# Values projected last and turned among the first attention steps, convolution split in the sample steps, history loads behind x

## The diff under test

Three parts. (1) The input projection's units are reordered, so that the queries follow the keys and the values come last; the values' eviction moves into attention step 0 on VectorE, their transposes (TensorE) and copies (VectorE) into steps 0 to 4, the load of the samples' queries to step 5 and the output of the values to a sample step; the last query block is rotated beside the values' unit. The staging buffer of the queries moves to a buffer of its own, so its zeroing happens earlier. (2) The split of the normed convolution leaves GpSimd, where it stood right behind the scaling; the high part is now written by ScalarE and the low part by VectorE in six of the sample steps. (3) ScalarE issues the loads of the convolution history and of the key cache behind its work on x and not ahead of it.

```diff
+IN_ORDER = list(range(9)) + [10, 11, 12, 13, 9]
+IN_K, IN_Q, IN_V = 8, 9, 13
+V_STEPS = {0: (0,), 1: (1,), 2: (2,), 3: (3, 4), 4: (5,)}
...
-        qs = take(2, 4, CH)
+        take(2, 4, CH)
...
+        qs = kwm.rearrange("p a b -> p (a b)").rearrange("p (a b c) -> p a b c", a=2, b=4)
...
@@ GpSimd
-            def conv_split(i):
-                pool.wait_ge(ln_y, CT * (i + 1))
-                pool.wait_ge(block_done, B_OUT0)
-                hi, lo = [v[:, CT:2 * CT, tok(i)].rearrange("p j (m f) -> p j f m", f=PH) for v in (a_hi, a_lo)]
-                nc.gpsimd.tensor_scalar(hi, conv_tok(i), 1.0, 1.0, ALU.mult, ALU.mult).then_inc(ln_hi, 1)
-                pool.wait_ge(ln_hi, i + 1)
-                nc.gpsimd.tensor_tensor(lo, conv_tok(i), hi.bitcast(F32), ALU.subtract).then_inc(ln_lo, 1)
...
             single(U_OUT0 + 1, U_OUT0)
-            for i in range(NT):
-                conv_split(i)
...
@@ TensorE
+                turns = {11: {1: (AX_KROPE, 0), 2: (AX_KROPE, 1), 3: (AX_KROPE, 2),
+                              4: (AX_Q0, 0), 5: (AX_Q0, 1), 6: (AX_Q0, 2)},
+                         12: {1: (AX_Q1, 0), 2: (AX_Q1, 1), 3: (AX_Q1, 2),
+                              4: (AX_Q2, 0), 5: (AX_Q2, 1), 6: (AX_Q2, 2)},
+                         13: {2: (AX_Q3, 0), 3: (AX_Q3, 1), 4: (AX_Q3, 2)}}.get(u, {})
...
-                    if u == 13:
-                        rope(AX_Q3, i, 13, qT[:, 3, :])
+
+            def flip_v(g):
+
+                pe.wait_ge(evicted, IN_V + 1)
+                if g >= 2:
+                    pe.wait_ge(v_copied, g - 1)
+                for i in range(4):
+                    n, at = (P, CH * (4 * g + i)) if g < 4 else (TB, TP + TB * (4 * g - 16 + i))
+                    r = tr(psum[0:n, 3 + 2 * (g % 2), P * i:P * i + P], vT[:, at:at + n], ident)
+                r.then_inc(v_turned, 1)
...
@@ TensorE, attention step
+                if isinstance(c, int):
+                    for g in V_STEPS.get(2 * c + p, ()):
+                        flip_v(g)
+                    if 2 * c + p == 5:
+                        pe.wait_ge(v_copied, 6)
+
-            pe.wait_ge(evicted, B_OUT0)
+            pe.wait_ge(evicted, IN_V)
...
@@ VectorE
-            project(8, kT)
-            project(9, vT)
+            project(IN_K, kT)
             for j in range(CT):
                 dve.wait_ge(conv_out[j], 32)
-            project(10, qT[:, 0, :])
+            project(IN_Q, qT[:, 0, :])
+            dve.wait_ge(conv_sum, CT * NG)
+            project(IN_Q + 1, qT[:, 1, :])
+            V.memset(qs[:, :, :, :], 0.0).then_inc(stat_done, 1)
+            V.tensor_scalar(nsink, cols[:, C_SINK:C_SINK + 5], -1.0, None, ALU.mult).then_inc(stat_done, 1)
...
+            def copy_v(g):
+                dve.wait_ge(v_turned, g + 1)
+                n, dst = (P, v128[:, 4 * g:4 * g + 4, :]) if g < 4 else (TB, v16[0:TB, 4 * g - 16:4 * g - 12, :])
+                V.tensor_copy(dst, psum[0:n, 3 + 2 * (g % 2), :].rearrange("p (a b) -> p a b", a=4)).then_inc(v_copied, 1)
+
+            def conv_low(i):
+                dve.wait_ge(ln_hi, i + 1)
+                hi, lo = [v[:, CT:2 * CT, tok(i)].rearrange("p j (m f) -> p j f m", f=PH) for v in (a_hi, a_lo)]
+                V.tensor_tensor(lo, conv_tok(i), hi.bitcast(F32), ALU.subtract).then_inc(ln_lo, 1)
...
@@ VectorE, attention step
+                if isinstance(c, int):
+                    n = 2 * c + p
+                    if n == 0:
+                        project(IN_V, vT)
+                    for g in V_STEPS.get(n, ()):
+                        copy_v(g)
+                    if n == 5:
+                        V.memset(obs[:, :, :], 0.0)
+                        V.tensor_copy(qss.rearrange("p b (j t) -> p b j t", j=4),
+                                      qT[:, :, TP:T].rearrange("p j (b t) -> p b j t", t=TB)).then_inc(qss_done, 1)
+                    if n - 2 * NCH - 2 in (0, 2, 4):
+                        conv_low((n - 2 * NCH - 2) // 2)
...
@@ ScalarE, start
-            for j in range(CT):
-                dma(hst[:, j, :, HP - HIST:HP], t["conv_hist"][j]).then_inc(hist_in, 16)
-            dma(kc[:, :, 0:WIN], t["kcache"]).then_inc(cache_in, 16)
...
                 high_part(0, k)
                 square(0, k)
+            act.wait_ge(pads, 1)
+            for j in range(CT):
+                dma(hst[:, j, :, HP - HIST:HP], t["conv_hist"][j]).then_inc(hist_in, 16)
+            dma(kc[:, :, 0:WIN], t["kcache"]).then_inc(cache_in, 16)
...
@@ ScalarE, attention step
+            def conv_high(i):
+                act.wait_ge(ln_y, CT * NT)
+                act.wait_ge(block_done, B_OUT0)
+                A(a_hi[:, CT:2 * CT, tok(i)].rearrange("p j (m f) -> p j f m", f=PH), conv_tok(i), ACT.Copy)\
+                    .then_inc(ln_hi, 1)
...
+                i = 2 * c + p - 2 * NCH - 1 if isinstance(c, int) else -1
+                if i in (0, 2, 4):
+                    conv_high(i // 2)
+                if i == 1:
+                    act.wait_ge(evicted, IN_V + 1)
+                    dma(t["v_p"], vT[:, TP - WIN:TP]).then_inc(kv_out, 16)
+                    dma(t["v_s"], vT[:, TP:T]).then_inc(kv_out, 16)
```

More of the change, by code:

```diff
@@ L215, in build @@
         obs = take(2, P)
-        nsink = take(5)
         st = take(2, 16)
+        nsink = mid[:, 4 * T + 2 * NB * P:4 * T + 2 * NB * P + 5]
         lnsq = uy.rearrange("p a g n -> p (a g n)")[:, 0:SQ_SLOTS * TN].rearrange("p (a b) -> p a b", a=SQ_SLOTS)
@@ L293, in build @@
         gact_own = sem("gates_act_own")
+        v_turned, v_copied, qss_done = sem("v_turned"), sem("v_copied"), sem("qss_done")
         vc_in, v_old_out, act_step = sem("cached_values_in"), sem("v_old_out"), sem("act_step")
@@ L300, in build @@
         block = es.enter_context(nc.Block())
[L303 to L307, removed]
+        AX_R0, AX_KROPE, AX_Q0 = 0, 3, 6
+        AX_LN = AX_Q0 + NT
+        AX_Q1, AX_Q2 = AX_LN + NT, AX_LN + 2 * NT
+        AX_SQ = AX_Q2 + NT
+        AX_Q3 = AX_SQ + NT
         AX_R1 = AX_Q3 + NT
@@ L390, in load @@
                     sp.wait_ge(w_split, split)
-                sp.dma_start(w_raw[:, s, :], t["wall"][u]).then_inc(w_in[s], 16)
+                sp.dma_start(w_raw[:, s, :], t["wall"][IN_ORDER[u] if isinstance(u, int) and u < U_OUT0 else u])\
+                    .then_inc(w_in[s], 16)
             load(0, 0, None)
@@ L403, in _ @@
                     .then_inc(taps_in, 16)
-            with sp.Fori(1, N_UNITS // 2) as i:
+            for u in range(2, U_OUT0):
+                load(u, u % 2, u - 1)
+            with sp.Fori(U_OUT0 // 2, N_UNITS // 2) as i:
                 for s in range(2):
@@ L656, in rope @@
                 aux(n + i, [(0, TN, (mats[:, K_PERM, :], src[:, tok(i)], True, True))])
[L658 to L663, removed]
             def ln_sums(i):
@@ L674, in beside @@
             def beside(u):
-                def ready(k):
[L677 to L691, removed]
+                turns = {11: {1: (AX_KROPE, 0), 2: (AX_KROPE, 1), 3: (AX_KROPE, 2),
[3 more added lines that the diff above has]
+                         13: {2: (AX_Q3, 0), 3: (AX_Q3, 1), 4: (AX_Q3, 2)}}.get(u, {})
+                def ready(k):
+                    if u == 11 and k == 1:
+                        pe.wait_ge(conv_read, CT * NG // 2)
+                    if k in turns:
+                        n, i = turns[k]
+                        j = (AX_Q0, AX_Q1, AX_Q2, AX_Q3).index(n) if n != AX_KROPE else None
+                        rope(n, i, IN_K if j is None else IN_Q + j, kT if j is None else qT[:, j, :])
                 return ready
@@ L720, in scores @@
                     b = n - 2 * NCH
+                    pe.wait_ge(qss_done, 1)
                     pe.wait_ge(cache_in, 16)
@@ L727, in scores @@
                 else:
-                    pe.wait_ge(q_staged, n + 2)
+                    pe.wait_ge(q_staged, n + 1)
                     w = CH * (c + 1) if isinstance(c, int) and c < 2 else 3 * CH
@@ L755, in weigh @@
                 pe.wait_ge(pt_done, n + 1)
+                if isinstance(n, int) and n == 0:
+                    pe.wait_ge(v_copied, 1)
                 if not (isinstance(c, int) and (c < 2 or c >= NCH)):
@@ L1100, in _ @@
                 glu(j)
-            project(8, kT)
-            project(9, vT)
+            project(IN_K, kT)
             for j in range(CT):
                 dve.wait_ge(conv_out[j], 32)
-            project(10, qT[:, 0, :])
+            project(IN_Q, qT[:, 0, :])
[3 more added lines that the diff above has]
+            V.tensor_scalar(nsink, cols[:, C_SINK:C_SINK + 5], -1.0, None, ALU.mult).then_inc(stat_done, 1)
             dve.wait_ge(cs_tab_in, 32)
             rope(AX_KROPE, kT, 0)
[L1108 to L1111, removed]
+            rope(AX_Q0, qT[:, 0, :], 1)
             dve.wait_ge(cache_in, 16)
@@ L1114, in _ @@
             V.tensor_copy(kc[:, :, WIN:SK], sample(kT[:, TP:T], 0, TB)).then_inc(kc_done, 1)
-            project(11, qT[:, 1, :])
```

(19 more changed lines are left out.)

## The computation

```python
def even_mixer(hn, pos, conv_hist, kv_hist, w_in, sink, cw, cb, lng, lnb, w_out):
    z = hn @ w_in                                            # 1024 -> 1792
    q = partial_rope(z[..., :A_Q].reshape(bsz, t, A_HEADS, HEAD_DIM), pos)          # 8 heads of 64
    k = partial_rope(z[..., A_Q:A_Q + A_KV].reshape(bsz, t, A_KV_HEADS, HEAD_DIM), pos)   # 2 heads
    v = z[..., A_Q + A_KV:A_Q + 2 * A_KV].reshape(bsz, t, A_KV_HEADS, HEAD_DIM)
    glu_a, glu_g = jnp.split(z[..., A_Q + 2 * A_KV:], 2, axis=-1)
    u = glu_a * jax.nn.sigmoid(glu_g)                        # 512 channels
    # attention over the own chunk of 64 and the two before it, a learned sink per head;
    # the samples attend to 128 cached rows and their own 16
    o = swa_prompt(q, k, v, sink)        # or swa_sample(q, k_all, v_all, sink)
    u_ext = jnp.concatenate([conv_hist.astype(u.dtype), u], axis=1)
    c = jax.nn.silu(layernorm(causal_dwconv(u_ext, cw, cb), lng, lnb))             # width 31
    y = jnp.concatenate([o.reshape(bsz, t, A_Q), c], axis=-1) @ w_out
    return y, k_all[:, -WINDOW:], v_all[:, -WINDOW:], u_ext[:, -(CONV_W - 1):]
# then per layer: x = x + y; x = x + relu(rmsnorm(x) @ w1)**2 @ w2
```

## Baseline

| | |
|---|---|
| median of 3 runs | 2986.74 us (2985.76 to 2991.51) |
| profiled execution | 2985.22 us, its span 2983.4 us, mean granted TensorE clock 0.978 |
| TensorE matmul busy | 2825.3 us (95%) |
| VectorE, ScalarE, GpSimd busy | 1079.6, 530.3, 809.6 us |
| 0 to 42.8 us | TensorE busy 14.62 us |
| 42.8 to 285 us (projection units) | TensorE busy 240.75 of 242.2 us, clock 1.00 |
| 285 to 328.9 us (into attention, its first six steps) | TensorE busy 17.16, VectorE 34.88, GpSimd 25.62 of 43.9 us, clock 0.61 |
| 328.9 to 402.3 us (steady prompt steps) | TensorE busy 71.45 of 73.4 us, clock 1.00 |
| 402.3 to 430.5 us (sample steps) | TensorE busy 26.16 of 28.2 us, clock 0.74 |

### One profiled run, no edit

The page is one execution under the profiler, slowest core; times in us unless marked ns, Lnnn a source line. Parts: engine busy times, 40 slices in busy tenths (PEclk is TensorE's granted clock), DMA queues, the critical chain, the costliest instruction groups (busy, mean ns, idle before and its releaser), DMA issues.

```text
span 2983.4 us, 39878 instructions
## 1 busy us (share of the span) xinstructions
PE 2825.3 (95%) x15943; PEld 2725.7 (91%) x15943; DVE 1079.6 (36%) x1473; ACT 530.3 (18%) x934; POOL 809.6 (27%) x582
## 2 busy tenths in 40 slices
PE   6998799999999999998999999998999999999995
PEld 5996679999999999998989888888999999999995
DVE  5117752422212222246545463553422222222225
ACT  3112540300100010022221313141211000100111
POOL 2544102222222222222121131233223222322221
PEclk9999889999999999998999999999999999999998
DMA  5321011111111111121224141332111111111111
GB/s 172 72 58 35 0 64 43 36 43 42 42 42 42 35 49 42 42 91 52 39 72 65 50 82 51 82 105 101 37 36 47 40 40 42 42 42 42 42 43 64
DMA packets 106515, 161.57 MB, mean 54 GB/s; under 512 B 55497, under 2 KB 66761, under 8 KB 105657
## 3 DMA queue, kind: packets, MB, share of 16 engines
q1 hardware_dynamic: 32368, 100.72, 12.2%
q10 hardware_dynamic: 73784, 58.55, 6.7%
q0 software_dynamic: 272, 0.98, 0.1%
HBM read 130.45 MB, written 24.47 MB: 52 GB/s over the span
## 4 chain that ended last, share of the span: by engine, by line
PE 90%; DVE 6%; ACT 2%; issue 1%; ACTq 1%; DVEq 0%; POOL 0%
PE psum L560 72%; PE psum L856 4%; PE psum L649 2%; PE psum L771 1%; PE psum L585 1%; PE psum L900 1%; PE psum L930 1%; PE psum L936 1%; PE psum L890 1%; PE psum L731 1%; DVE h_lo L1029 1%; DVE mid L1026 1%; ACT mid L1501 1%; PE psum L749 1%; PE psum L870 1%
## 5 line engine op out<-in xcount | busy, mean ns | idle before, releaser
L560 PE MATMUL psum<-a_hi,w_hi 128*128 128x384 f32 x2808 | 653.5, 340 | 43.5 <-DVE a_lo L984 38.2
L421 POOL TENSOR_SCALAR w_hi<-w_raw 128x1024 fp32r<-128x1024 f32 x191 | 203.8, 1067 | 1800.8 <-PE psum L560 1574.2
L560 PE MATMUL psum<-a_lo,w_hi 128*128 128x384 f32 x2808 | 643.2, 337 | 0.0
L560 PE MATMUL psum<-a_hi,w_lo 128*128 128x384 f32 x2808 | 642.3, 336 | 0.0
L560 PEld LDWEIGHTS psum<-a_hi,w_hi 128*128 128x128 f32 x2808 | 504.7, 190 | 51.5 <-issue 39.8
L560 PEld LDWEIGHTS psum<-a_lo,w_hi 128*128 128x128 f32 x2808 | 505.8, 190 | 0.0
L560 PEld LDWEIGHTS psum<-a_hi,w_lo 128*128 128x128 f32 x2808 | 505.1, 189 | 0.0
L424 POOL TENSOR_TENSOR w_lo<-w_raw,w_hi 128x1024 fp32r<-128x1024 f32 x191 | 458.5, 2400 | 15.9
L1018 DVE TENSOR_TENSOR low<-psum,low 128x1152 f32<-128x1152 f32 x144 | 195.5, 1357 | 661.3 <-PE psum L560 661.2
L560 PE MATMUL psum<-h_hi,w_hi 128*128 128x384 f32 x1536 | 350.2, 335 | 7.9 <-DVE h_lo L1029 7.9
L560 PE MATMUL psum<-h_lo,w_hi 128*128 128x384 f32 x1536 | 348.7, 334 | 0.0
(11 more groups left out here) (219 smaller groups left out, 2358.4 us busy)
## 6 DMA issues: line engine op xcount, KB each, us to landing
w_raw<-in_wall SPq DMA_DIRECT2D x191, 512.0 KB, 3.6
low<-in_x ACTq DMA_DIRECT2D x16, 576.0 KB, 9.0
high<-in_mem_in ACTq DMA_DIRECT2D x32, 257.0 KB, 4.0
out_mem_s<-high ACTq DMA_DIRECT2D x32, 257.0 KB, 3.0
out_x_spill<-low ACTq DMA_DIRECT2D x8, 576.0 KB, 2.7
low<-out_x_spill ACTq DMA_DIRECT2D x8, 576.0 KB, 8.6
out_y<-low ACTq DMA_DIRECT2D x8, 576.0 KB, 2.9
out_mix_spill<-mid ACTq DMA_DIRECT2D x3, 1152.0 KB, 4.7
```

The source lines that it names most:

```text
L421: nc.gpsimd.tensor_scalar(w_hi[:, s, :], w_raw[:, s, :], 1.0, 1.0, ALU.mult, ALU.mult)\
L560: r = mm(psum[:, z + i, 0:TN], w[:, s, k * P:(k + 1) * P], a[:, kk, tok(i)], start=first and n == 0, stop=last and n == 2)
```

## Measured

New time over old: 0.9954, so close to no change.

| | before | after |
|---|---|---|
| median of 5 runs each | 2986.74 us (2985.68 to 2991.51) | 2974.13 us (2973.12 to 2979.76) |
| ratio after to before | | 0.9954, 95% interval 0.9943 to 0.9965 |
| span of the profiled execution | 2983.4 us | 2971.3 us |

The change is faster by 12.6 us, clear of noise. It was forecast as 28 us faster, 2958.5 us with 2950 to 2968; the time lies above that range.

A forecast was written before the change was run, and what follows sets the result against it. TensorE was taken to bound nearly the whole program, so its waits count. Gains of 12.5 and 27.5 us less 6 and 6 us given back made 28 us, so 2958.5 us, range 2950 to 2968.

The forecast's parts named there:

- The start: Program start: with the histories behind x, ScalarE begins near 8.3 us, not 20.97, and the whole chain shifts by about 12.5 us.
- The sample steps: Sample steps of attention: three ScalarE copies and three VectorE subtractions, about 1.5 us each, give back 6 us of 9.
- Into attention: Passage from the last projection to the first scores: scores follow directly, near 284.5 us instead of 312.08, gaining 27.5 us.
- The first six steps: Attention steps 0 to 5: the values' eviction, copies, transposes and small set-up, with VectorE's chain already full, give back 6 us.
- The other side: Attention steps: more gaps could keep TensorE at half clock, costing up to 71 us, 3030 us in all; slower given 0.03.

The follow-up runs named there:

- both cures that were tried: Changed kernel with the taps reversed by GpSimd ahead of its first weight splits (ratio 0.9915), or by VectorE ahead of its first memset (ratio 0.9920).

## Review

### Why the forecast was wrong

The forecast was 28 us from four terms; 12.1 us came in the profiles (2983.4 to 2971.3 us), 12.6 us in the medians (2986.74 to 2974.13). Two terms failed, one was right in size, one was too large.

**The start (forecast 12.5 us gained, measured 1.4 us lost): the step that failed.** The argument was that ScalarE and VectorE could begin their work on x some 12.5 us earlier, and that the units would shift with it. The work did begin earlier: ScalarE at 8.3 us instead of 21.0. But it now ran beside GpSimd's reversal of the convolution taps, 31 tiny operations that had 4.8 us to themselves before. Beside a busy VectorE they took 22.5 us. Behind them stood a queue that the forecast did not follow: SyncE sends the taps out and in again, and the weights of unit 2 are the next load in that same queue. TensorE waited 11.6 us for them, and behind that wait its granted clock was 0.50 for 2 us and 0.68 for 2 more, and the two units there took 1.8 us longer than at full clock. What it had won by then, 12.0 us, it lost at unit 2: 12.0 less 11.6 less 1.8 is the 1.4 us lost. With the reversal moved ahead of GpSimd's weight splits and nothing else changed, it took 4.8 us again and the first scores came 9.2 us earlier (time 0.9915 of the kernel before, against 0.9954 for the change). With the history loads put back ahead of x it took 4.8 us as well, the start was as before within 0.6 us, and the time was the changed kernel's (0.9953): the earlier x brought nothing.

The sign was in the profile of the kernel before: in the passage into attention VectorE's 384-column add took 2.93 us, and another 4.07 us, beside GpSimd's split, and the same adds elsewhere 0.56 and 0.55 us. The forecast used that row for the passage and did not ask where else the two engines would now meet. The Trainium skill, SBUF — State Buffer, section "SBUF: two separate sides", states an exclusive lock, taken by whichever of the two starts first, for the whole instruction; the traces agree in both directions. Beside a stream of long VectorE operations the tiny GpSimd operations took 1.30 us each, one for each of VectorE's, and 9 fell into 1.2 us once it had ended; a long GpSimd subtraction of 4.18 us held a VectorE addition of 128x2 for 4.17 us.

**The sample steps (forecast 6 us given back, measured 11.9): a term mis-sized.** Three copies on ScalarE and three subtractions on VectorE were put at 1.5 us each, 9 us in all, from plain rows of 1,152 columns with 1.25 and 1.35 us; scaled by the columns those give 1.67 and 1.80 us, 10.4 us in all. They turn the convolution from phase order as they write it, in steps of eight elements, and took 2.94 to 2.98 us each, 17.7 us in all. In plain order the same columns took 1.48 and 1.76 us, and the stretch 31.8 us instead of 39.6 (27.6 before the change): 7.7 us are the turned order. The Trainium skill, SBUF — State Buffer, section "Door 1: The DMA port swizzle", says that SBUF is reached fastest when successive accesses stay in one 16-byte line, four fp32 values; that agrees in direction, and no run here tried a smaller step. The share that came back as time, 11.9 of 17.7 us against the forecast's 6 of 9, agrees by luck. With the split left on GpSimd, and none of the six operations in the stretch, it took 29.9 us, so that they cost 9.7 us of 17.7 in the turned order and 1.9 of 9.7 in plain order; the other 2.3 us came without them. In the trace of the kernel before, GpSimd's copy in this very form stood with 3.26 us for 1,536 columns, against 1.05 us for 1,024 plain ones; that was the row to scale from. TensorE was granted half of its full clock (1.2 instead of 2.4 GHz) for most of the stretch, a mean of 0.55 against 0.73 before. The inserted operations did not bring that fall about: the clock fell to half 4 us into the stretch, before the first of them began. With none of them there it fell 9.1 us in, and before the change 12.5 us in. Why it fell earlier is open.

**Into attention (forecast 27.5 us, measured 28.2): right, but for two causes that the forecast had not parted.** The first scores follow the last unit at once, at 285.3 us instead of 312.1. With the values left early and only the convolution split taken off GpSimd (and the histories behind x), the first scores came at 295.5 us: 16.6 of the 26.8 us between the two moments come with GpSimd getting out of VectorE's way, and the other 10.2 us with the values. Moving the values and leaving the split on GpSimd is no cure: the first scores came at 285.5 us, but the next six steps took 36.3 us instead of 19.4, and the whole kernel 0.9974 of before. Counted at the first sample scores, behind both, the values' place alone brought 7.0 us and the split's move alone 17.1, together 24.1, as the change has with both (24.0).

**The first six steps (forecast 6 us given back, measured 2.6):** 19.4 us against 16.8. In the profiles of four kernels that differ from the changed one elsewhere and have the same code here they took 22.6 to 22.9 us, with a granted clock of 0.70 and not 0.91; by those, 6 was not far off. Which of the two is usual for the changed kernel is open: four of its five runs lie within 1.3 us of each other (2973.12 to 2974.38 us), the profiled one among them.

**The other side** that was named, attention held at half clock throughout, did not come: the steady steps ran at 1.00.

So the main cause of the measured gain is the split's and the values' move away from the first scores, which took 24.0 us out ahead of the sample steps (402.9 to 378.9 us, the start's 1.4 us loss included). The sample steps put 11.9 us back, 9.7 of them by the split's new place there. The main cause of the miss is the start: the earlier x added nothing, since VectorE's earlier work starved the taps' reversal. Not shown by a run is the full 12.5 us at the start: both cures that were tried brought VectorE and GpSimd together somewhere else, and stopped at 9.2 and 10.2 us against the changed kernel.

### What to carry to other kernels

When an engine's work is moved earlier, list what the engine that shares its memory port does in the new place, and follow every queue behind that work to its last entry: here 18 us of delay to 31 tiny operations reached TensorE through a DMA queue as an 11.6 us wait for weights. Scale a new operation's time by its columns, and from a row with the same access order, of whatever engine. What small work inserted into a tight chain costs is no fixed share of its length: here six operations cost 9.7 of their 17.7 us where each took 3 us, and 1.9 of 9.7 us where each took 1.5 to 1.8.

### What the hardware showed

- The conflict of GpSimd and VectorE is per instruction and hurts most the one with many short operations. GpSimd's 31 operations of 128x4 took 4.8 us undisturbed and 22.5 us beside VectorE's operations of 1.35 to 1.42 us. VectorE's 31 took 8.3 us beside GpSimd's weight splits, the last 20 of them 1.4 us once the splits were over. The long operations mostly kept their length, 1.05 and 2.35 us for a split; where both engines had long ones, with the taps reversed first, one split took 2.16 and 2.76 us and two of VectorE's subtractions 3.49 and 3.52 instead of 1.41.
- The same copy and subtraction of 1,536 columns took 2.96 and 2.94 us written in steps of eight elements, and 1.48 and 1.76 us in plain order.
- The granted clock of the first attention steps differed between profiles of the same code there, 0.91 in one and 0.70 in four, and with it their length, 19.4 and 22.6 to 22.9 us. In the sample steps the clock fell to half 12.5 us after their start in the kernel before, 9.1 us in two others (the split left on GpSimd, and the split in plain order), and 4 us in the changed one, ahead of the work that the change put there. What decides either was not tried.
